# Three of four pairs of blocks by seven products, the down chunks spread between them, and one weight sum by accumulating transfers

**Profiler page.** The page is one execution under the profiler, slowest core; times in us unless marked ns, Lnnn a source line. Parts: engine busy times, 40 slices in busy tenths (PEclk is TensorE's granted clock), DMA queues, the critical chain, the costliest instruction groups (busy, mean ns, idle before and its releaser), DMA issues.

```text
span 3050.5 us, 43187 instructions
## 1 busy us (share of the span) xinstructions
PE 2978.3 (98%) x15416; PEld 2518.6 (83%) x15416; DVE 2356.9 (77%) x2327; ACT 1686.0 (55%) x2045; POOL 725.3 (24%) x373
## 2 busy tenths in 40 slices
PE   8999999999959999999999999999999999999998
PEld 7998999988847888888888888888888888888886
DVE  6545999986674597887979779797877979778778
ACT  3225888861223465565656556565555656556566
POOL 2445241401130032130303203031230303204000
PEclk9999999999979999999999999999999999999999
DMA  6332011123354465755657566665855657566686
GB/s 221 109 123 65 12 32 32 36 74 128 117 192 160 152 221 177 264 180 208 192 192 248 182 227 198 215 205 179 270 173 208 201 193 237 187 236 193 209 290 246
DMA packets 371435, 532.68 MB, mean 175 GB/s; under 512 B 36624, under 2 KB 311824, under 8 KB 371344
## 3 DMA queue, kind: packets, MB, share of 16 engines
q1 hardware_dynamic: 356464, 488.47, 47.0%
q0 software_dynamic: 10656, 38.80, 4.7%
q10 hardware_dynamic: 4224, 4.19, 0.4%
HBM read 470.59 MB, written 60.82 MB: 174 GB/s over the span
## 4 chain that ended last, share of the span: by engine, by line
PE 85%; DVE 5%; issue 4%; POOLq 2%; POOL 1%; DVEq 1%; ACT 1%; DMA 0%; SPq 0%; ACTq 0%
PE ps_y L1200 22%; PE ps_gu L1142 16%; PE ps_gu L1132 11%; PE ps_y L1142 10%; PE ps_y L1132 6%; PE ps_o L1008 6%; PE ps_pv L947 3%; PE ps_t L935 3%; PE ps_x L1168 2%; PE ps_s L853 1%; PE ps_s L852 1%; DVE nmax L1834 1%; POOLq L2310 1%; PE ps_x L1122 1%; POOLq L2302 1%
## 5 line engine op out<-in xcount | busy, mean ns | idle before, releaser
L2020 DVE TENSOR_TENSOR w_l<-w_raw,w_h 128x2048 fp32r<-128x2048 f32 x464 | 1050.3, 2285 | 188.6 <-ACT w_h L1572 188.0
L1572 ACT ACTIVATE w_h<-w_raw 128x2048 fp32r<-128x2048 f32 x468 | 888.4, 1914 | 312.7 <-DVE w_raw L2027 140.6
L2411 POOL TENSOR_TENSOR idx_s<-idx_e,no_shift 128x2 uint32<-128x2 uint32 x15 | 71.4, 4761 | 1411.4 <-ACT xg L1607 1411.4
L1200 PE MATMUL ps_y<-w_h,hh 128*128 128x512 f32 x1008 | 319.3, 398 | 0.0
L1200 PE MATMUL ps_y<-w_l,hh 128*128 128x512 f32 x1008 | 311.8, 390 | 0.0
L1200 PE MATMUL ps_y<-w_h,hl 128*128 128x512 f32 x1008 | 311.1, 390 | 0.0
L1142 PE MATMUL ps_gu<-w_h,x_h 128*128 128x512 f32 x704 | 278.2, 395 | 0.0
L1142 PE MATMUL ps_gu<-w_h,x_l 128*128 128x512 f32 x704 | 274.6, 390 | 0.0
L1142 PE MATMUL ps_gu<-w_l,x_h 128*128 128x512 f32 x704 | 274.1, 389 | 0.0
L2027 DVE TENSOR_TENSOR w_raw<-w_raw 128x2048 f32<-128x2048 f32 x112 | 255.7, 2283 | 0.0
L2414 POOL DMA_INDIRECT acc_d<-xg,idx_s x30 | 247.3, 8242 | 17.2 <-issue 17.2
(11 more groups left out here) (365 smaller groups left out, 6512.9 us busy)
## 6 DMA issues: line engine op xcount, KB each, us to landing
w_raw<-in_w_gate SPq DMA_DIRECT2D x256, 512.0 KB, 4.5
w_raw<-in_w_up SPq DMA_DIRECT2D x256, 512.0 KB, 6.2
w_raw<-in_w_down SPq DMA_DIRECT2D x128, 1024.0 KB, 5.8
xin<-in_x SPq DMA_DIRECT2D x16, 512.0 KB, 5.7
xln_d<-xln SPq DMA_DIRECT2D x16, 512.0 KB, 5.6
res<-xln_d SPq DMA_DIRECT2D x16, 512.0 KB, 3.2
h_d<-hid SPq DMA_DIRECT2D x16, 512.0 KB, 2.6
acc_d<-acc SPq DMA_DIRECT2D x16, 512.0 KB, 2.6
```

What stands on the lines that cost most here:

```text
L1200: last = nc.tensor.matmul(ps_y[g][:, c2 * 512:(c2 + 1) * 512], a[:, k, tok], w[:, slot, kk * D + c2 * 512:kk * D + (c2 + 1) * 512], start= ...
L1572: nc.scalar.activation(w_h[:, SLOT_OF[kind][n], :], w_raw[:, HOME_OF[kind][c], :], ACT.Copy).then_inc(w_hi, 1)
L2020: nc.vector.tensor_tensor(w_l[:, slot, :], w_raw[:, home, :], w_h[:, slot, :].bitcast(f32), ALU.subtract).then_inc(w_lo, 1)
```

**Starting point.**

| what | value |
|---|---|
| time, median of 3 (lowest, highest) | 3056.09 us (3054.78, 3057.16) |
| profiled execution: its time, its span | 3052.31 us, 3050.5 us |
| busy over the span: TensorE, VectorE, ScalarE, GpSimd | 98%, 77%, 55%, 24% |
| busy in 1500 to 2500 us: TensorE, VectorE, ScalarE | 1000.00, 802.47, 582.45 us |
| granted TensorE clock in 1500 to 2500 us | 1.00 |
| 900 to 1000 us: TensorE busy, granted clock | 77.97 us, 0.87 |
| hidden activations: copy by ScalarE, subtraction by VectorE (mean of one) | 592 ns, 685 ns |
| next expert's tokens: two copies by ScalarE, subtraction by VectorE | 598 and 595 ns, 690 ns |
| sum of a product's copy and its partner by VectorE | 680 ns |

**Computes.**

```python
def expert_choice_ffn(x, w_router, w_gate, w_up, w_down):
    ...
    cap = (CAPACITY_FACTOR * n_tok) // N_EXPERTS
    tok = x.reshape(n_tok, D)
    aff = jax.nn.softmax((tok @ w_router).astype(jnp.float32), axis=-1)
    gate, idx = lax.top_k(aff.T, cap)
    xe = jnp.take(tok, idx, axis=0)
    h = jax.nn.silu(jnp.einsum('ecd,edf->ecf', xe, w_gate)) * jnp.einsum('ecd,edf->ecf', xe, w_up)
    ye = jnp.einsum('ecf,efd->ecd', h, w_down) * gate[..., None].astype(x.dtype)
    out = jnp.zeros_like(tok).at[idx.reshape(-1)].add(ye.reshape(-1, D))
    return out.reshape(B, S, D)
```

**Patch.** Experts 1 to 14 now have one group of four blocks as before (seven products and eight plain ones) and two further pairs of blocks by seven products each: 7 + 8 + 7 + 7 = 29 products. The down chunks D0 to D4 are placed between the products of the second and third pair, D5 behind them, and D6 and D7, in halves, between the four rounds of token transposes of the next expert, which now stand at the end of the expert. The weight sum t1 is formed by two transfers that GpSimd issues, which add b11 from HBM to the chunk b12 in SBUF; t2 to t4 stay on VectorE. PSUM banks are assigned anew. On TensorE the plain chunk n0 is now multiplied ahead of t1.0, while in the order of the splits it stays behind it.

```diff
-        SEVEN_OPS = ("b11", "b21", "t1", "n0", "t2", "n1", "t3", "n2", "b22", "t4", "n3")
...
+        SEVEN_OPS = ("b11.0", "b21.0", "t1.0", "n0", "t2.0", "n1", "t3.0", "n2", "b22.0", "t4.0", "n3",
+                     "b21.1", "t1.1", "D0", "b11.1", "t2.1", "D1", "t3.1", "b21.2", "b22.1", "t4.1",
+                     "t1.2", "D2", "b11.2", "t2.2", "D3", "t3.2", "D4", "b22.2", "t4.2", "D5", "D6", "D7")
+        SEVEN_LOADS = ("b12.0", "b22.0", "b21.0", "b11.0", "n0", "n1", "n2", "n3", "b21.1", "b12.1", "b11.1", "b22.1",
+                       "D0", "D1", "b21.2", "b12.2", "b11.2", "b22.2", "D2", "D3", "D4", "D5", "D6", "D7")
+        SEVEN_HOMES = (1, 0, 2, 3, 4, 5, 4, 5, 3, 4, 1, 0, 2, 5, 2, 4, 5, 1, 0, 3, 0, 3, 4, 5)
...
+                   SEVEN: tuple(n % RING for n in range(27)) + (0, 3, 2, 1, 2, 3)}
...
+            def first_quad(e):
+                written(e, 0)
+                product(CHAIN, quad(0, 0), *ready(e, "b11.0"), True, True)
+                product(SECOND, quad(1, 0), *ready(e, "b21.0"), True, True)
+                pe.wait_ge(y_ready, GROUPS * e - 1)
+                plain_block(e, "n0", 0, 0, False)
+                plain_block(e, "n0", 0, 1, True)
+                pe.wait_ge(s_split, 2 * e)
+                product(OTHER, mixed(0), *ready(e, "t1.0"), True, True)
+                copied(e, 0, 1)
+                added(e, 0, 1)
...
+            def second_quad(e):
+                product(SECOND, quad(1, 0), *ready(e, "b21.1"), True, True)
+                hidden_transposes(e, 2)
+                added(e, 0, 3)
+                product(OTHER, mixed(0), *ready(e, "t1.1"), True, True)
+                written(e, 8)
+                pe.wait_ge(y_ready, GROUPS * e)
+                down_part(e, SEVEN, 0, (0,))
+                product(CHAIN, quad(0, 0), *ready(e, "b11.1"), True, True)
...
             def stage_e7(e):
                 pe.wait_ge(x_lo, XR * (e + 1))
-                for q in range(QUADS):
-                    seven_products(e, q)
-                pe.wait_ge(hf_ready, GROUPS * FBLK * e + (2 * FBLK - 2))
-                for m in range(KF // 2):
-                    down(e, SEVEN, m)
-                    if m < 2:
-                        hidden_transposes(e, FBLK - 2 + m)
-                    if 2 <= m < 2 + XR:
-                        x_round(e + 1, m - 2, False)
+                first_quad(e)
+                second_quad(e)
+                third_quad(e)
+                hidden_transposes(e, 6)
+                down(e, SEVEN, 5)
+                hidden_transposes(e, 7)
+                pe.wait_ge(h_split, FBLK * e + FBLK)
+                x_round(e + 1, 0, False)
+                for n in range(1, XR):
+                    down_part(e, SEVEN, 6 + (n - 1) // 2, ((n - 1) % 2,))
+                    x_round(e + 1, n, False)
+                down_part(e, SEVEN, 7, (1,))
 
...
+                hidden_hi(e, 6, False)
+                hi("D6")
+                hidden_hi(e, 7, False)
+                hi("D7")
                 after = follows(SEVEN, e)
-                for m in range(KF // 2):
-                    if m < 2:
-                        hidden_hi(e, FBLK - 2 + m, False)
-                    if 2 <= m < 2 + XR:
-                        x_hi_copy(e + 1, m - 2, False, after == SEVEN)
-                    if m == 6 and after == SEVEN:
-                        mixed_hi(e)
-                    if m == 2:
-                        w_hi_copy(SEVEN, e, N_UP[SEVEN] + 4)
-                    if m == 3:
-                        for k in (5, 6, 7):
-                            w_hi_copy(SEVEN, e, N_UP[SEVEN] + k)
-                    if m >= 4:
-                        w_hi_copy(after, e + 1, m - 4)
+                for n in range(XR):
+                    x_hi_copy(e + 1, n, False, after == SEVEN)
+                    if n < 2:
+                        w_hi_copy(after, e + 1, n)
+                if after == SEVEN:
+                    mixed_hi(e)
+                w_hi_copy(after, e + 1, 2)
                 y_out(e, False)
+                w_hi_copy(after, e + 1, 3)
...
-            def sum_1(e, q):
-                weight_sum(e, q, "t1", "b12", "b11", ALU.add, "b11", "b12")
-
             def sum_2(e, q):
-                weight_sum(e, q, "t2", "t1", "b22", ALU.add, "b22")
+                dve.wait_ge(*summed(e, q, 1))
+                weight_sum(e, q, "t2", "t1", "b22", ALU.add, "b22", "b11")
 
             def sum_3(e, q):
...
+                lo("D5")
+                hidden(e, 15, hf[:, 1, 1, :], CHAIN[:, FB:2 * FB], False)
+                hidden_lo(e, 6)
+                lo("D6")
+                hidden_lo(e, 7)
+                lo("D7")
                 after = follows(SEVEN, e)
-                for m in range(KF // 2):
-                    if m < 2:
-                        hidden_lo(e, FBLK - 2 + m)
-                    if 2 <= m < 2 + XR:
-                        x_lo_sub(e + 1, m - 2, False)
-                    if m == 2:
-                        w_lo_sub(SEVEN, e, N_UP[SEVEN] + 4)
-                    if m == 3:
-                        for k in (5, 6, 7):
-                            w_lo_sub(SEVEN, e, N_UP[SEVEN] + k)
-                    if m == 5 and after == SEVEN:
-                        mixed_sums(e)
-                        sum_1(e + 1, 0)
-                    if m == 7 and after == SEVEN:
-                        mixed_lo(e)
-                        sum_2(e + 1, 0)
-                    if m >= 4:
-                        w_lo_sub(after, e + 1, m - 4)
+                x_lo_sub(e + 1, 0, False)
+                w_lo_sub(after, e + 1, 0)
+                x_lo_sub(e + 1, 1, False)
+                w_lo_sub(after, e + 1, 1)
+                x_lo_sub(e + 1, 2, False)
+                x_lo_sub(e + 1, 3, False)
+                if after == SEVEN:
+                    mixed_sums(e)
+                w_lo_sub(after, e + 1, 2)
+                if after == SEVEN:
+                    mixed_lo(e)
+                    sum_2(e + 1, 0)
+                w_lo_sub(after, e + 1, 3)
 
...
+            def sum_1(e, i):
+                ex = bass.ds(e, 1)
+                c = load_at["b12." + str(i)]
+                f = F_OF[2 * i + 3 if i else 2]
+                pool.wait_ge(*landed(SEVEN, e, c))
+                dst = w_raw[:, SEVEN_HOMES[c], :].rearrange("p (k u f) -> p k u f", k=KC, u=2)
+                for u, w in enumerate((w_gate, w_up)):
+                    src = w[ex, 0:KC * P, f * FB:(f + 1) * FB]
+                    pool.dma_start(dst[:, :, u, :], src.rearrange("o (k p) f -> p (o k) f", p=P),
+                                   accum_op=ALU.add).then_inc(t_first, 16)
+
+            def stage_e(e, kind):
+                if kind == SEVEN:
+                    sum_1(e, 1)
+                    sum_1(e, 2)
+                if kind != LAST:
                     gather(e + 1, False)
+                    if follows(kind, e) == SEVEN:
+                        sum_1(e + 1, 0)
                     scatter(e)
 
-            steps(pool, E, stage_e)
+            def stage_e7(e):
+                stage_e(e, SEVEN)
+
+            expert_steps(pool, stage_e, stage_e7)
 
```

More of the change, by code:

```diff
@@ L364, in encoder_layer @@
+        FREED_BY = {FIRST: tuple(range(NCHUNK)), LAST: tuple(range(NCHUNK)), SEVEN: SEVEN_FREE}
         SLOT_OF = {FIRST: tuple(c % RING for c in range(NCHUNK)), LAST: tuple(c % RING for c in range(NCHUNK)),
-                   SEVEN: tuple(n % RING for n in range(OPS[SEVEN] - RING)) + tuple(range(RING))}
+                   SEVEN: tuple(n % RING for n in range(27)) + (0, 3, 2, 1, 2, 3)}
         def first_of(e):
@@ L381, in load_of @@
                 return n
-            if n < QUADS * PER:
-                return 8 * (n // PER) + SEVEN_HOME[SEVEN_OPS[n % PER]]
-            return NUP + n - QUADS * PER
+            name, _, i = SEVEN_OPS[n].partition(".")
+            return load_at[SUM_HOME[name] + "." + i if name in SUM_HOME else SEVEN_OPS[n]]
         def come(kind, upto, home):
-            return 16 * sum(2 if c < NUP else 1 for c in range(upto) if HOME_OF[kind][c] == home)
+            return 16 * sum(2 if TWO_PARTS[kind][c] else 1 for c in range(upto) if HOME_OF[kind][c] == home)
         def landed(kind, e, c):
@@ L1194, in down @@
                 pe.wait_ge(h_split, FBLK * e + (m + 1))
-                for kk, g in ((0, 0), (0, 1), (1, 0), (1, 1)):
+                for kk, g in itertools.product(halves, range(GROUPS)):
                     k = 2 * m + kk
@@ L1203, in down @@
                                 start=k == 0 and q == 0, stop=k == KF - 1 and q == 2)
-                last.then_inc(dn_done, 1)
+                if 1 in halves:
+                    last.then_inc(dn_done, 1)
             def stage_e(e, kind):
@@ L1231, in mixed @@
                 return lambda kk: (s_h[:, i, kk, :], low[:, i % 2, kk, :])
[L1233 to L1289, removed]
@@ new lines, in first_quad @@
+            def first_quad(e):
[9 more added lines that the diff above has]
+                added(e, 0, 1)
```

(202 more changed lines are left out.)

204 lines of the change are left out of this document (69 added, 135 removed).

**Outcome.** The edit cost 16.8% of the run time.

The changed kernel takes 3567.93 us (median of 4, 3563.79 to 3573.51) against 3056.42 us: ratio 1.1676, 95% interval 1.1655 to 1.1696. It is slower by 511 us.

What follows compares the result with a forecast made beforehand. TensorE was taken to set the time, with VectorE under 93%. 3056 - 38 (removed products) + 124 (boundary waits) + 35 (token transposes) = 3177 us, and some more for clock and untimed transfers: 3185 us, range 3120 to 3255.

Steps and rivals of the forecast that it cites:

- the two waits that the prediction summed up: TensorE's waits for n0 at 13 expert boundaries, 124 us, and at the token transposes of 14 experts, 35 us.
- The change removes one product per expert, 38 us.: On TensorE, one product of 2.72 us fewer in each of 14 experts: 38 us less.
- VectorE stays under 93%, so it is not the limit.: VectorE's added splits, sum and additions: 11 us per expert on 105, still under 93% of 128 us.
- TensorE waits 9.6 us at each boundary, where n0's split stands behind the mixed matrices, t1 and t2: 124 us.: At 13 expert boundaries, a 17.7 us chain to n0's split against 8.2 us of TensorE work, after transposes: 124 us.
- About 2.5 us per expert at the token transposes, 35 us.: First token transposes wait for the last hidden split, second for a queued token split: some 2.5 us, 14 times.
- Accumulating transfers are untimed here: GpSimd's transfers that add b11 to b12: named as a reason for some more time, given no size.
- some more: Unsized addition to the 3177 us sum, for TensorE's lower clock where it idled and for untimed accumulating transfers.
- Clock: TensorE's clock, granted at 0.87 where it idled (900 to 1000 us), would add some more time, unsized.
- the boundary term: TensorE's wait for n0 of about 9.6 us at 13 expert boundaries: 124 us.

**Why the direction was right and the size wrong.**

The prediction was slower, 3185 us in 3120 to 3255; the measured time is 3568 us. The main cause of the slowdown is the weight sum that GpSimd's accumulating transfers form: a second pass over HBM that adds b11 to the loaded chunk b12. Without these transfers (t1 is then b12 alone) the changed kernel took 3285 us in place of 3568, 283 of the 511 us of loss, in one execution; with the plain chunk n0 split ahead of t1.0 the same removal took 292 us (3496 to 3205 us, four executions each). With the same transfers without the addition it took 3371 us, so 197 us of the 283 are the accumulation itself, whose second 512 KB landed 16.5 us after issue against 9.2 us plain, and 86 us the plain pass.

How it costs is in the trace. Three steps stand in series: the load must land, then the sum must land, then ScalarE copies and VectorE subtracts. Twice per expert ScalarE was idle for the landing (7.7 and 10.4 us in one expert), and VectorE, which works in program order, held a hidden split and a partial sum behind that subtraction; TensorE waited 6.8 and 10.0 us for these two. In 1500 to 2500 us they were 41.7 and 51.4 us of its waits, and without the transfers both are gone. The third sum of an expert, t1.0, has longer time to land and was not waited for in this way; but the plain load of b11.0, issued 1.2 us behind its second transfer, took 13.3 us to land and held ScalarE another 3.0 us. No run moved the held work ahead of the wait.

The direction was not luck: the two waits that the prediction summed up were there, and measured at 80 us and about 28 us they still outweigh the 38 us gained. The size was lost in what it left out.

Point by point:

- *The change removes one product per expert, 38 us.* Nothing contradicts it: the matmuls are the same but for 14 x 12 fewer, and 12 still take 2.72 us at full clock. The gain is hidden under 32 us of idle time in one expert.
- *VectorE stays under 93%, so it is not the limit.* Right: its share fell. But the conclusion that its added work costs nothing was wrong. With t1 summed by VectorE in place of the transfers, and n0 ahead, the kernel took 3293 us: 204 us less than with the transfers, and 88 us more than with no such sum, of the 96 us that three sums per expert take, with VectorE busy 83%. TensorE's waits for partial sums doubled, from 25.4 to 51.8 us in 1500 to 2500 us. With an expert's nine other sums shortened to 64 columns 69 us went, where VectorE's busy time fell by 241 us (2516.7 to 2275.9). So a sum costs where TensorE waits for what VectorE does behind it; that it is the place in the chain and not the load is argued from this, as no run moved a sum and kept the load.
- *TensorE waits 9.6 us at each boundary, where n0's split stands behind the mixed matrices, t1 and t2: 124 us.* The mechanism is in the trace: 9.2 us per boundary, 9.2 x 13 = 120 us. What it was worth is less: n0 split ahead of t1.0 gave 71 us with the transfers and 80 us without them. TensorE then waits for a partial sum instead, without the transfers 3.6 us per expert where it had not waited before.
- *About 2.5 us per expert at the token transposes, 35 us.* Right in size where nothing else delayed them: without the transfers and with n0 ahead TensorE waited 1.7 us for the last hidden split and 0.3 us for token splits, 2.0 us per expert or 28 us. In the changed kernel it was 1.7 and 2.1 us.
- *"Accumulating transfers are untimed here".* This is the step that failed. The term was left out of the sum, as an unpriced "some more", while the change put the transfers between a load and the copy that everything behind it in ScalarE's program waited for. The trace of the kernel before had bounds: loads of 512 KB landed in 4.5 and 6.2 us (medians), and plain transfers of 512 KB that GpSimd issued in an idle stretch in 3.9 us; a load and a second pass in series are some 8 us by these rows, before any price of adding, ahead of a copy that ScalarE makes in program order, three times per expert. The measured series is 5.5 + 0.5 + 0.5 + 16.7 us. In time the term measured 283 us where the sum had nothing. Such a bound would at best have priced the plain pass, 86 us as it came out; for the 197 us of the accumulation the kernel before had no row.
- *A spread order that only moves the down chunks costs nothing else.* Silently assumed, and wrong, the second step that failed: with no second pass and n0 ahead the kernel was still 3205 us, 149 us over the kernel before, although it has a product less in each of 14 experts. Of these 187 us of lost time (149 + 38) the long sums made 69. Where the other 118 us go is in the trace of the kernel with short sums: TensorE's matmuls wait 1.9 us per expert for a partial sum, 1.9 for a down chunk's split, 1.7 for the last hidden split and 0.3 for token splits, 5.8 us or some 81 us in 14 experts, and some 40 us are slower matmuls (2980.9 us busy, where 2978.3 - 38 would do). The last two waits are the 28 us that the prediction had. Why the others arise stays open: no run took them away one by one, and none parted the place of the down chunks from the added splits and additions of the third pair.
- *Clock.* The prediction expected "some more" from it. In the changed kernel TensorE needed 139.2 us of busy time for an expert's 128.4 us of work, at a granted clock of 0.91. Over the whole execution this is about 128 us of the 559 us that were lost (521 in the profiled executions and the 38 gained); 431 us are idle time. So the unpriced clock alone was as large as the boundary term. It came back as the waits went: in 1500 to 2500 us the granted clock was 0.92 in the changed kernel, 0.96 without the transfers, 0.98 with n0 ahead too, 0.99 with short sums as well.

The loss therefore reads: 283 us second pass (197 the accumulation, 86 the pass), 80 us the order of n0, 69 us the long sums, 118 us not isolated, minus 38 us of removed products: 512 us. Each part holds the slower matmuls that came with it. The parts were taken away in this order; in another they share out a little differently (n0 first gave 71 us, the second pass then 292). And the second pass is priced against no sum at all: a sum must be formed, and with VectorE forming it, and n0 ahead, the kernel was still 236 us slower than before.

In this kernel the time of the software queue, less the 167 us it took without the second pass (5.1% of 3282.7), was 283 us with the addition (12.6% of 3571.5) and 136 us without it (9.0% of 3368.9): 2.1 times. (This 283 us is time of the queue; that the loss in device time is the same figure is chance.) There is a parallel in the Trainium skill: "Collectives: The Full Stack", section "The bandwidth ceiling: the fold count and why AG ≠ RS ≠ AR", says that ReduceScatter, a collective that adds, isn't slower because of the addition but because "the add needs two source reads", and has the copying AllGather at a measured 1.93 times its rate. The 2.1 here is near that, though this is no collective, and whether reads or the number of packets make it cannot be seen in these traces.

The Trainium skill's "DMA: Bandwidth & Descriptors", section "Bandwidth", gives 6.15 us for a plain 1 MB that GpSimd issues from HBM, as time in which the DMA engines are busy. The two plain halves here landed 9.2 us after the second's issue, which holds the issue and other loads beside it, so that figure by itself would have been too low a price even for the plain pass.

**What to carry to other kernels.**

Work moved from an engine with room to a transfer is not free: price it as a latency in the program of whoever waits for it, as load, issue, and landing in series, and look at what that engine, and those behind it, could do meanwhile; putting that work ahead of the wait suggests itself, but no run here tried it. Where an operation has no row, put its lower bound from the nearest rows into the sum instead of a remark, and widen the range above it. And when products are reordered, compare what stands between a producer and its consumer on every engine: a counter that counts splits in order makes a chunk that is needed early wait for all that are split ahead of it (9.2 us per expert here).

**What the runs showed of the hardware.**

- Accumulating transfers of GpSimd from HBM to SBUF, 512 KB in rows of 1 KB, landed 11.3 and 16.5 us after issue (medians of the two of a sum), plain ones in their place 7.8 and 9.2 us. They went out in far more packets than plain ones. Over the 10656 packets of the kernel without a second pass, the 84 transfers took 55008 - 10656 = 44352 packets with addition (528 each, 993 bytes on average) and 22752 - 10656 = 12096 without (144 each). Their issue on GpSimd took longer too, by the rows of the two kernels, first with the addition:

```profile
L2542 POOL DMA_DIRECT2D w_raw<-in_w_up x17 | 32.4, 1906 | 0.0
```

```profile
L2542 POOL DMA_DIRECT2D w_raw<-in_w_up x20 | 15.9, 797 | 0.0
```

- Waits of 9 to 10 us cost twice. In the two 25 us stretches that hold such a wait the mean granted clock was 0.80 and 0.77, so part of them was at 1.2 GHz in place of 2.4. The 24 matmuls of n0 right behind the wait of 9.18 us took 8.47 us; the 24 matmuls of n0 in the kernel before took 5.44 us. First the kernel after, then before:

```profile
1749.23 8.47 PE ps_y L1157 x24
```

```profile
1600.68 5.44 PE ps_y L1142 x24
```
